# Shift 2 of a DiT block: vector products in 512-column units, part of them beside the first up product

## The chip, the cores and the metric

The kernel runs on one core of a Trainium2 chip. The metric is the device time of one execution in microseconds, as the median of several. One core has TensorE (matrix products into PSUM, eight banks of 512 float32 columns), VectorE, ScalarE, GpSimd and SyncE (SP), which here only issues loads.

## What is computed

One layer of a diffusion transformer with a Fourier mixer, in float32, for 512 tokens of width 2048. A conditioning vector `c` gives six vectors of 2048 numbers, each a product with its own 2048 columns of `w_ada`:

```python
mod_x = (silu(c) @ w_ada + b_ada)[:, None, :]
sh1, sc1, ga1, sh2, sc2, ga2 = split(mod_x, 6, axis=-1)
hx = modulate(x, g_norm_mix, sh1, sc1)      # rmsnorm(x, g) * (1 + scale) + shift
x = x + ga1 * fourier_mix(hx, fno_w_out)    # real part of a 2D FFT, then @ w_out
h2 = modulate(x, g_norm_ffn, sh2, sc2)
x = x + ga2 * (square(relu(h2 @ w_ffn_in)) @ w_ffn_out)    # inner width 8192
return rmsnorm(x, g_final)
```

The change is about how `sh2`, shift 2, is computed. It is first needed for `h2`.

## The kernel before

**Stages.** (1) The normalised tokens are transformed along the sequence and the channels, up to about 110 us. (2) The mix product multiplies the transform by `w_out`: 16 units `(d, q)`, four blocks `d` of 512 output columns by four groups `q` of 512 input channels (`mix_units`, L60). (3) The prelude turns the updated tokens, modulates them, and multiplies them by the first 512 columns of `w_ffn_in`. (4) Fifteen periods follow, each with a piece of the up and down product, and (5) an end.

**The modulation vectors.** 2048 rows of `w_ada` are 16 tiles of 128. A load `("ada", j, k)` brings tile `k` of vector `j`, 128 partitions x 2048 columns (1 MB). VectorE multiplies it by `silu[:, k]`, one scalar per partition, and adds it to an accumulator 128 x 2048 (`gemv`, L788; L807 for the first tile, L811 for the others). What is left is a sum over the 128 partitions, made by TensorE with ones (`row_sums`, L1336, for the gates, `add_share` at L1297 for the others). Gate 1 and scale 2 use `acc_a` one after the other, shift 2 uses `acc_b`. The last five tiles of scale 2 go to TensorE (`gemv_rows`, L1289). A sum that must lie along the partitions is copied by ScalarE (`rows_of`) and turned by TensorE (`turn_rows`, L1305), and VectorE adds the bias (`turned_rows`, L863).

**The mix loop.** For each unit VectorE makes sum and difference of its weights (`mix_sums`, L909 and L912), and then runs two or three products; the list `between` (L62) says how many. After units 5, 9 and 13 it combines a block (L952, L955), and after 7, 9 and 13 it updates x (L964, L968). TensorE runs the products of a unit with plain float32 matmuls (L1403, L1414, L1424, and L1406, L1427 at the last group of a block), each shown as two records. Before unit 6 it makes the column sums of gate 1 (L1339), and scale 2 may begin only behind them, since it overwrites `acc_a`. In unit 15 the five tiles of scale 2 for TensorE lie between the parts (`late_step`, L1448), with the sum of `acc_b` and its turning. The order is gate 1, shift 2, scale 2.

**Loads.** SP issues all of them in one fixed list `units`, into a ring of four slots `raw` of 1 MB each. A load waits until the unit four places ahead is consumed (L396), and everything behind it on SP waits too. The weights of the mix have slots of their own (L385). GpSimd spills xres to memory once x is updated (L443).

**The prelude.** `diag` (L1029) holds the inverse norm of the tokens. For each of 16 tiles `k` TensorE turns four token blocks into a PSUM bank (`turn_tokens`, L1504, four banks, three tiles ahead), ScalarE applies scale and shift and copies the high part (L615, L619), VectorE makes the low part (L1044), and TensorE runs twelve matmuls (L1271 to L1273). A load `("up", i)` is split in halves, high part by ScalarE (L588), low part by VectorE (L1019), into four slots `stp`. Each engine's program order is the order of the code:

```python
for k in range(DT):                       # VectorE
    if k % 2 == 1 and k // 2 + 2 < UPS:
        up_low(k // 2 + 2)
    dve.wait_ge(h2_hi, k + 1)
    # low part of tile k, then h2_lo
```

Of the kernel before, what the change touches and what calls it, by code (L numbers as in the profile page):

```python
# [9 lines left out]
def fourier_ffn_block(nc, x, c, w_ada, vectors, bias_rows, g_final, w_mix, w_mix_first, w_ffn_in, w_ffn_out,  # L10
# [10 lines left out]
    P = 128  # L21
# [39 lines left out]
    others = [("ada", j, k) for j in (GATE1, SHIFT2, SCALE2) for k in range(DT)]  # L61
    between = [3] + [2] + [3] * 11 + [2] + [3] + [LATE]  # L62
    assert sum(between) == len(others)
    runs, mix_after = [], []
    for i, w in enumerate(mix_units):
        runs.append(others[:between[i]])
        others = others[between[i]:]

        mix_after.append(len(units) - SHIFT_LAST * (i == 0))
        units += [("up", 0)] * (i == len(mix_units) - 1) + runs[-1]  # L70
# [17 lines left out]
    MODS_READY = MODS1 + 3  # L88
    units += up_units[1:]
    UNROLLED = 4  # L90
    GATE2_AT = (9, HS, HS + 3, HS + 6)
# [34 lines left out]
    def prelude_slot(m):  # L126

        return (m + (2 if m < 2 else 3)) % SLOTS
# [38 lines left out]
    with ExitStack() as ctx:  # L167
# [114 lines left out]
        gemv_step = sem("gemv_step")  # L282
        col_sum = sem("col_sum")
# [53 lines left out]
        def _(sp):  # L337
            def unit_source(w, chunk):
# [6 lines left out]
                if w[0] == "ada":  # L345
                    return ada_v[:, w[2], w[1] * D:(w[1] + 1) * D]
                if w[0] == "up":
                    return up_v[:, UK * w[1]:UK * (w[1] + 1), bass.ds(chunk * CH, CH)]
# [3 lines left out]
            def consumed(w):  # L352

                if w in pe_order:
                    return gemv_pe, pe_order.index(w) + 1
                if w[0] == "ada":
                    return gemv_step, ada_order.index(w) + 1
# [70 lines left out]
        def _(pool):  # L428
            pool.dma_start(w0[:, :], w_mix_first).then_inc(w0_in, 16)

            for i in range(2):
                if i == 0:
                    pool.wait_ge(shift_added, 1)
                else:
                    pool.wait_ge(col_sum, 3)
# [13 lines left out]
            pool.wait_ge(col_sum, 4)  # L449
# [4 lines left out]
        def _(act):  # L454
# [42 lines left out]
            def rows_of(i):  # L497
# [9 lines left out]
                if i >= 1:  # L507
# [3 lines left out]
                                     banks[:, (4, 5, 5, 3, 1)[i], 0:width], ACT.Copy)\  # L511
# [71 lines left out]
            def up_high(m):  # L583
# [3 lines left out]
                act.wait_ge(w_used, MU - 1 if m < 2 else MU if m in (2, 5) else MU + m - 2)  # L587
# [6 lines left out]
            rows_of(3)  # L594
# [11 lines left out]
            rows_of(4)  # L606

            act.wait_ge(mod_step, MODS_READY)
            for k in range(DT):
                if k % 2 == 1 and k // 2 + 2 < UPS:  # L610
                    up_high(k // 2 + 2)
# [3 lines left out]
                nc.scalar.activation(hmod[:, k % 2, :], banks[:, 4 + k % 4, :], ACT.Identity,  # L615
# [109 lines left out]
            act.wait_ge(col_sum, 4)  # L725
# [27 lines left out]
        def _(dve):  # L753
# [34 lines left out]
            def gemv(j, k):  # L788
# [9 lines left out]
                if k == 0:  # L798
                    if j == SHIFT2:
                        dve.wait_ge(chan_sum, 2 * GROUPS)  # L800
                    elif j in (SCALE2, GATE2):
                        dve.wait_ge(col_sum, {SCALE2: 1, GATE2: 3}[j])
# [191 lines left out]

            def run_gemvs(n, first=0, last=DT):
                for _, j, k in runs[n][first:last]:
                    gemv(j, k)
# [26 lines left out]
            up_low(0)  # L1024
            up_low(1)
# [8 lines left out]
            turned_rows(SHIFT2, 0)  # L1034
            dve.wait_ge(rows_turned, 5)
# [4 lines left out]
            for k in range(DT):  # L1040
                if k % 2 == 1 and k // 2 + 2 < UPS:
                    up_low(k // 2 + 2)
                dve.wait_ge(h2_hi, k + 1)
                nc.vector.tensor_tensor(acts[:, k, 1, :], hmod[:, k % 2, :], acts[:, k, 0, :].bitcast(F32),  # L1044
                                        ALU.subtract).then_inc(h2_lo, 1)

# [221 lines left out]
        def _(pe):  # L1268
# [179 lines left out]
            def late_step(i):  # L1448
                if i == 1:
                    pe.wait_ge(gemv_step, SCALE1_STEPS + SHIFT1_STEPS + 2 * DT)  # L1450
                    add_share(3, acc_b, True).then_inc(col_sum, 1)
                elif i == 3:
                    turn_rows(3, 0)
# [45 lines left out]
            def turn_tokens(k):  # L1499

                if k >= 4:
                    pe.wait_ge(hmod_done, k - 3)
                for t in range(TT):
                    mm = nc.tensor.matmul(banks[:, 4 + k % 4, P * t:P * (t + 1)],  # L1504
# [5 lines left out]
            LEAD = 3  # L1510
            gemv_rows(SCALE2, DT - 2)
            gemv_rows(SCALE2, DT - 1)
            pe.wait_ge(gemv_step, SCALE1_STEPS + SHIFT1_STEPS + 3 * DT - LATE)
# [3 lines left out]
            turn_rows(4, 2)  # L1517
# [3 lines left out]
            def up_step(slot, m, first):  # L1521

                for kk in range(2):
                    k = 2 * m + kk
                    if first:
                        if k + LEAD < DT:
# [75 lines left out]
            pe.wait_ge(gemv_step, SCALE1_STEPS + SHIFT1_STEPS + 4 * DT - LATE)  # L1602
# [88 lines left out]
```

## Time and profile before

| | us |
|---|---|
| median of 3 runs | 1662.5 (1661.98 to 1663.88) |
| profiled execution, its time | 1665.92 |
| span of its trace | 1664.1 |
| TensorE matmuls busy | 1605.1 |
| VectorE busy | 1265.8 |
| ScalarE busy | 551.4 |

The difference between a span and its time lies outside the instructions. Times within the trace count from the start of the span. The mix units 1 to 15 run from about 137 to 302 us, the prelude from 310 to about 368. The page gives the chain of work that ended last; a timeline has every instruction with its start, and in brackets the idle time before it with what ended it. Matmuls overlap, so that their pitch, from one start to the next, says more than their duration.

### The profile page before, as it was taken

What the parts mean: (1) busy time and instruction counts of PE and PEld (TensorE: products, weight loads), DVE (VectorE), ACT (ScalarE), POOL (GpSimd) and SP (SyncE); (2) the same over time, 40 slices, a digit from 0 to 9 for tenths busy, and PEclk for the clock granted to TensorE, in tenths of its full rate; (3) what the DMA queues carried; (4) which work ended last, traced back from release to release, by engine and by line L of the source; (5) the groups of instructions that cost most, each with busy time, mean ns of one, the idle gap of its engine ahead of it and who ended that gap; (6) DMA issues with size and microseconds to landing.
All of it is one profiled execution on the core that took longest, in us unless ns stands there. A gap on an engine that the chain in (4) does not pass through costs nothing.

```text
span 1664.1 us, 18341 instructions
## 1 busy us (share of the span) xinstructions
PE 1605.1 (96%) x6989; PEld 1232.4 (74%) x6989; DVE 1265.8 (76%) x1152; ACT 551.4 (33%) x678; POOL 16.8 (1%) x30
## 2 busy tenths in 40 slices
PE   6899989899999999999999999999999999999995
PEld 5663333588888888888888888888888888888874
DVE  6739998448888888886868686777777777777777
ACT  5410002353233333333333333333333333333333
POOL 0000000100000000000000000000000000000000
PEclk9999999999999999999999999999999999999998
DMA  9999998713535344332323333333333323232342
GB/s 354 365 391 357 413 350 347 286 51 109 195 117 187 129 174 139 139 127 81 122 94 108 101 101 101 101 101 101 101 102 100 113 89 126 76 126 77 126 177 102
DMA packets 94923, 272.65 MB, mean 164 GB/s; under 512 B 4332, under 2 KB 5660, under 8 KB 80924
## 3 DMA queue, kind: packets, MB, share of 16 engines
q1 hardware_dynamic: 91616, 249.91, 41.9%
q0 software_dynamic: 3120, 22.07, 3.7%
q8 instruction: 30, 0.49, 0.1%
q14 instruction: 13, 0.11, 0.0%
q10 hardware_dynamic: 144, 0.07, 0.0%
HBM read 263.64 MB, written 8.39 MB: 163 GB/s over the span
## 4 chain that ended last, share of the span: by engine, by line
PE 81%; DVE 13%; DMA 3%; issue 2%; ACT 1%; SPq 0%; ACTq 0%; DVEq 0%
PE banks L1271 15%; PE banks L1272 15%; PE banks L1273 15%; PE banks L1571 11%; PE banks L1573 11%; PE banks L1575 11%; DVE acc_a L811 4%; DVE acc_b L811 2%; DVE mixw L909 1%; DMA raw<-in_w_ada 1%; PE banks L1504 1%; PE banks L1289 1%; DMA gate_w<-in_w_ada 1%; DMA raw<-in_w_ffn_out 0%; DMA xres<-in_x 0%
## 5 line engine op out<-in xcount | busy, mean ns | idle before, releaser
L1101 DVE TENSOR_TENSOR stp<-raw,stp 128x1024 fp32r<-128x1024 f32 x330 | 402.3, 1223 | 156.6 <-ACT stp L668 153.7
L668 ACT ACTIVATE stp<-raw 128x1024 fp32r<-128x1024 f32 x330 | 343.2, 1054 | 524.0 <-PE banks L1273 234.0
L1271 PE MATMUL banks<-acts,stp 128*128 128x512 f32 x1024 | 399.6, 390 | 0.0
L1272 PE MATMUL banks<-acts,stp 128*128 128x512 f32 x1024 | 398.4, 389 | 0.0
L1273 PE MATMUL banks<-acts,stp 128*128 128x512 f32 x1024 | 398.4, 389 | 0.0
L1571 PE MATMUL banks<-stp,hid 128*128 128x512 f32 x840 | 326.9, 389 | 0.1
L1573 PE MATMUL banks<-stp,hid 128*128 128x512 f32 x840 | 326.8, 389 | 0.0
L1575 PE MATMUL banks<-stp,hid 128*128 128x512 f32 x840 | 326.8, 389 | 0.0
L1122 DVE TENSOR_TENSOR dacc<-dacc,banks 128x1024 f32<-128x1024 f32 x202 | 245.6, 1216 | 14.3 <-PE banks L1575 14.3
L1273 PEld LDWEIGHTS banks<-acts,stp 128*128 128x128 f32 x1024 | 192.2, 188 | 39.9
L1271 PEld LDWEIGHTS banks<-acts,stp 128*128 128x128 f32 x1024 | 192.2, 188 | 39.8 <-DVE stp L1101 0.4
L1272 PEld LDWEIGHTS banks<-acts,stp 128*128 128x128 f32 x1024 | 192.3, 188 | 39.5
L1571 PEld LDWEIGHTS banks<-stp,hid 128*128 128x128 f32 x840 | 157.7, 188 | 33.2 <-DVE stp L1101 0.5
L1575 PEld LDWEIGHTS banks<-stp,hid 128*128 128x128 f32 x840 | 157.7, 188 | 32.7
L1573 PEld LDWEIGHTS banks<-stp,hid 128*128 128x128 f32 x840 | 157.6, 188 | 32.7
L811 DVE SCALAR_TENSOR_TENSOR acc_a<-raw,silu,acc_a 128x2048 f32<-128x2048 f32 x31 | 72.8, 2349 | 13.2 <-DMA raw<-in_w_ada 6.5
L646 ACT ACTIVATE hid<-hsum 128x512 fp32r<-128x512 f32 x45 | 28.5, 633 | 138.1 <-DVE hsum L1064 93.6
L1403 PE MATMUL banks<-mixw,fe 128*128 128x512 f32 x128 | 64.7, 629 | 8.6 <-DVE mixw L912 7.5
L1414 PE MATMUL banks<-mixw,fd 128*128 128x512 f32 x128 | 61.7, 606 | 0.0
L1077 DVE TENSOR_TENSOR raw<-raw 128x1024 f32<-128x1024 f32 x30 | 36.7, 1223 | 32.6 <-DMA raw<-in_w_ffn_out 32.6
L1052 DVE TENSOR_TENSOR sq<-sq 128x1024 f32<-128x1024 f32 x32 | 37.8, 1222 | 30.4 <-ACT sq L634 30.4
L646 ACT ACTIVATE hid<-sq 128x512 fp32r<-128x512 f32 x60 | 37.4, 624 | 68.9 <-DVE sq L1061 62.4
(181 smaller groups left out, 1219.7 us busy)
## 6 DMA issues: line engine op xcount, KB each, us to landing
raw<-in_w_ada SPq DMA_DIRECT2D x80, 1024.0 KB, 7.9
raw<-in_w_ffn_in SPq DMA_DIRECT2D x64, 1024.0 KB, 6.3
raw<-in_w_ffn_out SPq DMA_DIRECT2D x64, 1024.0 KB, 5.1
mixw<-in_w_mix SPq DMA_DIRECT2D x16, 1024.0 KB, 9.9
gate_w<-in_w_ada POOLq DMA_DIRECT2D x16, 1024.0 KB, 5.3
xres<-in_x SPq DMA_DIRECT2D x4, 1024.0 KB, 9.3
xmix_d<-xres POOLq DMA_DIRECT2D x4, 1024.0 KB, 11.1
xmix<-xmix_d SPq DMA_DIRECT2D x4, 1024.0 KB, 7.9
```

The lines of the kernel that those rows point to most:

```text
L646: nc.scalar.activation(hid[:, a, :, 0, :], quarters[a], ACT.Copy).then_inc(h_hi, 1)
L668: nc.scalar.activation(stp[:, slot, 0, :, :], source.rearrange("p (a n) -> p a n", a=2), ACT.Copy).then_inc(w_hi, 1)
L811: ins = nc.vector.scalar_tensor_tensor(acc[:, :], source, silu[:, k:k + 1], acc[:, :], ALU.mult, ALU.add)
L1101: nc.vector.tensor_tensor(stp[:, slot, 1, :, :], source.rearrange("p (a n) -> p a n", a=2), stp[:, slot, 0, :, :].bitcast(F32), ALU.subtra ...
L1122: nc.vector.tensor_tensor(dst, dst, banks[:, b:b + 2, :], ALU.add).then_inc(d_read, 1)
L1271: nc.tensor.matmul(bank, w_hi_ap, m_hi, start=first, stop=False)
L1272: nc.tensor.matmul(bank, w_hi_ap, m_lo, start=False, stop=False)
L1273: return nc.tensor.matmul(bank, w_lo_ap, m_hi, start=False, stop=last)
L1403: mm = nc.tensor.matmul(bank, fe[:, 2 * q + i, tok], mixw[n % MIX_SLOTS][:, i, :], start=(q == 0 and i == 0), stop=False, skip_group_check ...
L1571: nc.tensor.matmul(banks[:, b + tt, :], hid[:, q, kk, 0, tok], stp[:, slot, 0, kk, :], start=(kk == 0 and q not in (2, 3, 6)), stop=False, ...
L1573: nc.tensor.matmul(banks[:, b + tt, :], hid[:, q, kk, 0, tok], stp[:, slot, 1, kk, :], start=False, stop=False, skip_group_check=True)
L1575: mm = nc.tensor.matmul(banks[:, b + tt, :], hid[:, q, kk, 1, tok], stp[:, slot, 0, kk, :], start=False, stop=kk == HALF_T - 1, skip_group ...
```

## The change

Shift 2 is no longer loaded by tiles of 2048 columns. A unit `("shift2", b, q)` brings the 512 columns of block `b` for four of the 16 tiles, again 1 MB, and VectorE makes four products of 512 columns from it, each waiting for the one before (`shift2_unit`). Sixteen units make shift 2, block by block. The first seven stand in the mix loop behind scale 2's eleven tiles; gate 1 and scale 2 move up, and units 5 to 14 of the loop have two products each. The other nine units run on VectorE in the prelude, one after the low part of each of tiles 0 to 8, and their loads stand in the list between those of the up weights. The sum over the partitions is made per block by four matmuls with a single column of ones (`shift2_sums`), whose result is already along the partitions: the row copy and turning for shift 2 are gone. VectorE adds the bias block by block (`shift2_mods`) before tiles 0, 4, 8 and 12, and ScalarE waits for it there. The sums use PSUM bank 7, so the turned tokens have three banks and a lead of two tiles. Two up loads, four halves, are split before the last update of x, where it was one load; in the prelude the halves come one later.

```diff
@@ -58,8 +58,11 @@
     mix_units = [(d, q) for d in range(DB) for q in range(GROUPS)]
-    others = [("ada", j, k) for j in (GATE1, SHIFT2, SCALE2) for k in range(DT)]
-    between = [3] + [2] + [3] * 11 + [2] + [3] + [LATE]
+    early_shift2 = 7
+    shift2 = [("shift2", b, q) for b in range(DB) for q in range(DT // UK)]
+    others = [("ada", j, k) for j in (GATE1, SCALE2) for k in range(DT)]
+    others[-LATE:-LATE] = shift2[:early_shift2]
+    between = [3, 2, 3, 3, 3, 2] + [2] * 9 + [LATE]
     assert sum(between) == len(others)
@@ -85,9 +88,10 @@
     MODS1 = 5
-    MODS_READY = MODS1 + 3
-    units += up_units[1:]
+    MODS_READY = MODS1 + 2
+    units += shift2[early_shift2:10] + [("up", 2)] + shift2[10:14] + [("up", 3)] + shift2[14:]
     UNROLLED = 4
+    TURNS = 3
     GATE2_AT = (9, HS, HS + 3, HS + 6)
@@ -125,7 +129,7 @@
-        return (m + (2 if m < 2 else 3)) % SLOTS
+        return (m + 3) % SLOTS
@@ -344,6 +349,9 @@
                     return ada_v[:, w[2], w[1] * D:(w[1] + 1) * D]
+                if w[0] == "shift2":
+                    first = SHIFT2 * D + COLS * w[1]
+                    return ada_v[:, UK * w[2]:UK * (w[2] + 1), first:first + COLS]
                 if w[0] == "up":
@@ -353,6 +361,8 @@
                     return gemv_pe, pe_order.index(w) + 1
+                if w[0] == "shift2":
+                    return col_step, UK * (shift2.index(w) + 1)
                 if w[0] == "ada":
@@ -432,7 +442,7 @@
                 else:
-                    pool.wait_ge(col_sum, 3)
+                    pool.wait_ge(col_sum, 2)
                 nc.gpsimd.memset(acc_a[:, :], 0.0).then_inc(acc_zero, 1)
@@ -584,14 +594,15 @@
                 act.wait_ge(raw_full[u % RAW], filled[u])
-                act.wait_ge(w_used, MU - 1 if m < 2 else MU if m in (2, 5) else MU + m - 2)
+                act.wait_ge(w_used, MU - 2 if m < 4 else MU + m - 3)
                 nc.scalar.activation(stp[:, prelude_slot(m), 0, :, :],
...
             up_high(1)
-            rows_of(3)
+            up_high(2)
+            up_high(3)
             act.wait_ge(x_updated, DB - 1)
@@ -603,16 +614,18 @@
             nc.scalar.activation(rms[:, 1, :], mean[:, 1, :], ACT.Sqrt).then_inc(rms_done, 1)
-            rows_of(4)
+            rows_of(3)
...
             for k in range(DT):
-                if k % 2 == 1 and k // 2 + 2 < UPS:
-                    up_high(k // 2 + 2)
+                if k % 2 == 1 and 4 <= k // 2 + 3 < UPS:
+                    up_high(k // 2 + 3)
+                if k % UK == 0:
+                    act.wait_ge(mod_step, MODS_READY + k // UK + 1)
                 act.wait_ge(h2_turned, k + 1)
...
                     act.wait_ge(h2_lo, k - 1)
-                nc.scalar.activation(hmod[:, k % 2, :], banks[:, 4 + k % 4, :], ACT.Identity,
+                nc.scalar.activation(hmod[:, k % 2, :], banks[:, 4 + k % TURNS, :], ACT.Identity,
                                      scale=mods[:, SCALE2, k:k + 1],
@@ -992,9 +1005,36 @@
+            def shift2_unit(w):
+
+                u = position[w]
+                _, b, q = w
+                acc = acc_b[:, COLS * b:COLS * (b + 1)]
+                dve.wait_ge(raw_full[u % RAW], filled[u])
+                for i in range(UK):
+                    k = UK * q + i
+                    source = raw[:, u % RAW, COLS * i:COLS * (i + 1)]
+                    if k == 0:
+                        nc.vector.tensor_scalar(acc, source, silu[:, 0:1], None, ALU.mult).then_inc(col_step, 1)
+                    else:
+                        dve.wait_ge(col_step, DT * b + k)
+                        nc.vector.scalar_tensor_tensor(acc, source, silu[:, k:k + 1], acc,
+                                                       ALU.mult, ALU.add).then_inc(col_step, 1)
+
+            def shift2_mods(b):
+
+                dve.wait_ge(shift2_sum, b + 1)
+                tiles = slice(UK * b, UK * (b + 1))
+                nc.vector.tensor_tensor(mods[:, SHIFT2, tiles], banks[:, 7, tiles],
+                                        vec_t[:, SHIFT2 * DT + UK * b:SHIFT2 * DT + UK * (b + 1)],
+                                        ALU.add).then_inc(mod_step, 1)
+
             def run_gemvs(n, first=0, last=DT):
-                for _, j, k in runs[n][first:last]:
-                    gemv(j, k)
+                for w in runs[n][first:last]:
+                    if w[0] == "shift2":
+                        shift2_unit(w)
+                    else:
+                        gemv(w[1], w[2])
@@ -1021,8 +1061,8 @@
-            up_low(0)
-            up_low(1)
+            for m in range(4):
+                up_low(m)
             update_pairs()
@@ -1031,18 +1071,20 @@
             dve.wait_ge(rows_turned, 4)
-            turned_rows(SHIFT2, 0)
-            dve.wait_ge(rows_turned, 5)
             turned_rows(SCALE2, 2)
...
             for k in range(DT):
-                if k % 2 == 1 and k // 2 + 2 < UPS:
-                    up_low(k // 2 + 2)
+                if k % 2 == 1 and 4 <= k // 2 + 3 < UPS:
+                    up_low(k // 2 + 3)
+                if k % UK == 0:
+                    shift2_mods(k // UK)
                 dve.wait_ge(h2_hi, k + 1)
...
                                         ALU.subtract).then_inc(h2_lo, 1)
+                if early_shift2 + k < len(shift2):
+                    shift2_unit(shift2[early_shift2 + k])
@@ -1446,11 +1488,6 @@
             def late_step(i):
-                if i == 1:
-                    pe.wait_ge(gemv_step, SCALE1_STEPS + SHIFT1_STEPS + 2 * DT)
-                    add_share(3, acc_b, True).then_inc(col_sum, 1)
-                elif i == 3:
-                    turn_rows(3, 0)
                 gemv_rows(SCALE2, DT - LATE + i - 1)
@@ -1498,23 +1535,32 @@
-                if k >= 4:
-                    pe.wait_ge(hmod_done, k - 3)
+                if k >= TURNS:
+                    pe.wait_ge(hmod_done, k - TURNS + 1)
                 for t in range(TT):
-                    mm = nc.tensor.matmul(banks[:, 4 + k % 4, P * t:P * (t + 1)],
+                    mm = nc.tensor.matmul(banks[:, 4 + k % TURNS, P * t:P * (t + 1)],
                                           xres[:, t, P * k:P * (k + 1)], diag[:, t, :], start=(t == 0), stop=True,
...
-            LEAD = 3
+            def shift2_sums(b):
+
+                pe.wait_ge(col_step, DT * (b + 1))
+                for k in range(UK * b, UK * (b + 1)):
+                    mm = nc.tensor.matmul(banks[:, 7, k:k + 1], acc_b[:, P * k:P * (k + 1)], ones[:, 0:1],
+                                          start=True, stop=True, skip_group_check=True)
+                mm.then_inc(shift2_sum, 1)
+
+            LEAD = TURNS - 1
             gemv_rows(SCALE2, DT - 2)
             gemv_rows(SCALE2, DT - 1)
-            pe.wait_ge(gemv_step, SCALE1_STEPS + SHIFT1_STEPS + 3 * DT - LATE)
+            pe.wait_ge(gemv_step, SCALE1_STEPS + SHIFT1_STEPS + 2 * DT - LATE)
             add_share(1, acc_a).then_inc(col_sum, 1)
...
             turn_tokens(0)
-            turn_rows(4, 2)
+            turn_rows(3, 2)
+            shift2_sums(0)
             for k in range(1, LEAD):
@@ -1523,6 +1569,8 @@
                     if first:
+                        if k % UK == UK - LEAD and k + LEAD < DT:
+                            shift2_sums((k + LEAD) // UK)
                         if k + LEAD < DT:
```

## Rows read from the trace of the kernel before

**Rows 1.** Timeline, TensorE in the mix: start, us, instruction, idle before and releaser.

```profile
184.72 3.60 PE L1339 MATMUL banks<-acc_a,ones 128*128 128x512 f32 x8
...
209.34 1.88 PE L1403 MATMUL banks<-mixw,fe 128*128 128x512 f32 x4
...
218.21 1.88 PE L1403 MATMUL banks<-mixw,fe 128*128 128x512 f32 x4
...
233.40 3.78 PE L1403 MATMUL banks<-mixw,fe 128*128 128x512 f32 x4 [6.16 <-DVE mixw L912]
...
245.01 1.88 PE L1403 MATMUL banks<-mixw,fe 128*128 128x512 f32 x4
...
257.33 1.88 PE L1403 MATMUL banks<-mixw,fe 128*128 128x512 f32 x4
...
284.95 1.96 PE L1403 MATMUL banks<-mixw,fe 128*128 128x512 f32 x4 [0.52 <-DVE mixw L912]
```

**Rows 2.** Windows: stretch, busy us by engine, clock, DMA share, GB/s.

```profile
285.00:309.00 24.00, 19.65 (x86) 5.38 (x86) 10.50 (x13) 6.50 (x15) 3.94 (x6) 0.96 0.80 266
309.00:315.00 6.00, 5.19 (x29) 5.19 (x30) 1.49 (x6) 2.08 (x4) 1.04 (x2) 0.60 1.01 396
315.00:366.00 51.00, 51.00 (x279) 44.07 (x279) 20.37 (x24) 27.24 (x38) 0.00 (x0) 1.00 0.35 132
```

**Rows 3.** Timeline, TensorE in the prelude.

```profile
315.75 0.48 PE L1271 MATMUL banks<-acts,stp 128*128 128x512 f32 x1
...
318.59 1.05 PE L1504 MATMUL banks<-diag,xres 128*128 128x128 f32 x8
...
322.22 1.05 PE L1504 MATMUL banks<-diag,xres 128*128 128x128 f32 x8
```

**Rows 4.** Timeline, VectorE in the mix.

```profile
190.49 1.22 DVE L909 TENSOR_TENSOR mixw<-mixw 128x1024 f32<-128x1024 f32 x1
...
223.73 1.22 DVE L952 TENSOR_TENSOR gated<-gated,banks 128x1024 f32<-128x1024 f32 x1
...
230.87 1.22 DVE L909 TENSOR_TENSOR mixw<-mixw 128x1024 f32<-128x1024 f32 x1
...
233.26 7.25 DVE L811 SCALAR_TENSOR_TENSOR acc_b<-raw,silu,acc_b 128x2048 f32<-128x2048 f32 x3
```

**Rows 5.** Groups of VectorE instructions by form: busy us, mean ns, idle before.

```profile
L811 DVE SCALAR_TENSOR_TENSOR acc_b<-raw,silu,acc_b 128x2048 f32<-128x2048 f32 x15 | 35.2, 2348 | 1.0
...
L882 DVE SCALAR_TENSOR_TENSOR modp<-spec,mods,modp 128x512 fp32r<-128x512 f32 x16 | 10.9, 747 | 1.5 <-ACT modp L519 1.5
...
L1019 DVE TENSOR_TENSOR stp<-raw,stp 128x1024 fp32r<-128x1024 f32 x8 | 9.7, 1224 | 21.2 <-ACT stp L588 21.2
...
L807 DVE TENSOR_SCALAR acc_b<-raw,silu 128x2048 f32<-128x2048 f32 x1 | 1.3, 1287 | 0.0
```

**Rows 6.** Timeline, VectorE in the last update.

```profile
295.31 0.69 DVE L983 TENSOR_TENSOR gated<-gated,banks 128x512 f32<-128x512 f32 x1 [7.33 <-ACT gated L601]
296.03 0.69 DVE L986 TENSOR_TENSOR gated<-gated,banks 128x512 f32<-128x512 f32 x1
```

**Rows 7.** Timeline, TensorE from the last mix unit to the first turn.

```profile
287.89 1.06 PE L1297 MATMUL banks<-acc_b,ones 128*32 128x512 f32 x8
...
298.37 0.66 PE L1305 MATMUL banks<-ident,rows_late 128*128 128x128 f32 x4
...
309.81 2.08 PE L1504 MATMUL banks<-diag,xres 128*128 128x128 f32 x8 [5.16 <-DVE diag L1029]
```

**Rows 8.** Timeline, VectorE at the first tile of the prelude.

```profile
312.98 0.17 DVE L856 SCALAR_TENSOR_TENSOR mods<-mods,vec_t 128x16 f32<-128x16 f32 x1
314.67 0.69 DVE L1044 TENSOR_TENSOR acts<-hmod,acts 128x512 fp32r<-128x512 f32 x1 [1.51 <-ACT acts L619]
```

**Rows 9.** Landing of the load issued at 324.8, and the page's modulation loads.

```profile
DMA to landing us min/median/max: 5.0/5.0/5.0
...
raw<-in_w_ada SPq DMA_DIRECT2D x80, 1024.0 KB, 7.9
```

More of the change, by code:

```diff
@@ L69, in fourier_ffn_block @@
         mix_after.append(len(units) - SHIFT_LAST * (i == 0))
-        units += [("up", 0)] * (i == len(mix_units) - 1) + runs[-1]
+        units += [("up", 0), ("up", 1)] * (i == len(mix_units) - 1) + runs[-1]
     up_units = [("up", q) for q in range(DT // UK)]
@@ L282, in fourier_ffn_block @@
         gemv_step = sem("gemv_step")
+        col_step, shift2_sum = sem("col_step"), sem("shift2_sum")
         col_sum = sem("col_sum")
@@ L447, in _ @@
                 pool.dma_start(gate_w[:, :], ada_v[:, k, GATE2 * D:(GATE2 + 1) * D]).then_inc(gate_in, 16)
-            pool.wait_ge(col_sum, 4)
+            pool.wait_ge(col_sum, 3)
             pool.dma_start(gfin[:, :], g_final.to_broadcast([P, D])).then_inc(gfin_in, 16)
@@ L510, in rows_of @@
                 nc.scalar.activation((rows if i < 3 else rows_late)[:, 0:width],
-                                     banks[:, (4, 5, 5, 3, 1)[i], 0:width], ACT.Copy)\
+                                     banks[:, (4, 5, 5, 1)[i], 0:width], ACT.Copy)\
                     .then_inc(rows_out, 1)
@@ L724, in _ @@
             last_high(1)
-            act.wait_ge(col_sum, 4)
+            act.wait_ge(col_sum, 3)
             nc.scalar.activation(gate[:, :].rearrange("p (a n) -> p a n", a=DB),
@@ L801, in gemv @@
                     elif j in (SCALE2, GATE2):
-                        dve.wait_ge(col_sum, {SCALE2: 1, GATE2: 3}[j])
+                        dve.wait_ge(col_sum, {SCALE2: 1, GATE2: 2}[j])
                     if j in (GATE1, GATE2):
@@ L1601, in _ @@
             pe.wait_ge(h_relu, 2 * CHUNKS)
-            pe.wait_ge(gemv_step, SCALE1_STEPS + SHIFT1_STEPS + 4 * DT - LATE)
+            pe.wait_ge(gemv_step, SCALE1_STEPS + SHIFT1_STEPS + 3 * DT - LATE)
             row_sums(acc_a, 0)
```

## The prediction

> **What bounds the kernel now.** I read the page first: TensorE is busy nearly all the time from about 315 us on, so nothing after that can be gained except by letting it begin earlier. What is in question is the stretch before. The timeline of TensorE through the mix product [rows 1] shows how close two engines run there. A plain mix unit takes TensorE 8.87 us (209.34 to 218.21) and the last of a block of columns 12.32 (245.01 to 257.33), and its pieces follow one another without a gap. VectorE needs 9.6 us for a unit with three products of 2048 columns (2.39 for the sums of the mix weights, then 7.25) [rows 4]. So VectorE leads the chain, but TensorE is only a little behind. It loses time in few places: at 233.40 it has waited 6.16 us, and the matmuls after the wait take 3.78 us where they took 1.88, which is the granted clock at half speed: this unit lasts 11.61 us, 2.74 more than a plain one. Between 257.33 and 284.95, where it waited 0.52, three plain units took 27.6 us, 1.0 more than they need. In all TensorE could reach unit 15 some 10 us earlier, and no more, however much VectorE sheds.
>
> The windows [rows 2] show the other half. From 315 to 366 us, the first up product (the prelude), TensorE is busy all 51 us and VectorE 20.4. One tile takes TensorE 3.63 us (318.59 to 322.22) [rows 3].
>
> **Part 1: the mix product.** Sixteen products of 2048 columns leave it, and seven units of four products of 512 columns come in. A 2048 product costs VectorE 2.45 us in a chain (three in 7.25, of 2.35 each) [rows 4, 5]. A product of 512 columns with a scalar per partition has a row, L882: 0.747 us [rows 5]. Each waits for the one before, and a dependent pair of 512 columns starts 0.72 apart at 0.69 each [rows 6], so 0.03 is added: 0.78 for three of the four. An instruction that waits for nothing starts 0.09 before the end of the one ahead (two of 1.22 and 1.23 us from 230.87 fill 2.39 although their own link adds 0.03) [rows 4], so the last costs 0.66. **A unit is 3.0 us**, 2.73 where the first is a plain multiplication (1.29 against 2.35 at 2048, so about 0.27 less at 512) [rows 5]. The ends: 2.66, if links cost nothing, and 3.2, if each costs the 0.10 of the 2048 products. I take 3.0, since the short pair is the nearer row.
>
> Walk VectorE from unit 6. The column sums of gate 1 end at 188.3 on TensorE [rows 1], as before, and scale 2 uses the same accumulator, so its first product, now moved up to unit 6, waits for them, some 6 us. It (1.4) and one more (2.27) follow, and the sums of unit 7 start at 192.0, later than the 190.49 of before [rows 4]. From there to those of unit 10 took 40.38 us; three 2048 products fewer leave 33.0: 225.1, and TensorE starts unit 10 at 227.6 (2.53 later, as 230.87 to 233.40) where it could at 227.1. From 227.6: 8.87, 12.32, then 8.87 three times end at 275.4; VectorE has unit 13 ready by 250.7, unit 14 at 266.0 (two shift units, combination and update of 7.14 us as 223.73 to 230.87) and unit 15 at 274.4, each just ahead of TensorE. **Unit 15 starts at 275.4 instead of 284.95: 9.5 us gained**, of the 17.6 that VectorE sheds in products (15 at 2.45 and one at 1.3, less five units at 3.0 and two at 2.73); the rest goes into the wait at unit 6 and finds TensorE busy. The loads don't bind: three per 8.87 us is less than four per 9.57.
>
> **Part 2: the end of the mix.** The eight matmuls that add up acc_b and the four turns leave unit 15: 0.88 and 0.59 us at their pitch (durations 1.06 and 0.66) [rows 7], 1.5 gained. Two more halves of up weights (2.4 us of VectorE) come before the last update, hidden in VectorE's wait until 295.31 [rows 6]. The chain over update, squares and diag is the same, and so is TensorE's wait of 5.16 us at half clock behind it (2.08 for what takes 1.05 later) [rows 7, 3]. The row sums of scale 2 turned, four matmuls of one column (eight weight loads) must now come before the first shift: at the 0.11 us per record of a token turn 0.9 us, 0.5 to 2 at half clock; of it 0.7 delays the first tile, since TensorE has one turn less ahead. **Balance at the first tile: 11.0 gained, 0.7 lost.** Its low part on VectorE, before at 314.67 [rows 8], starts at 304.3; call this t.
>
> **Part 3: nine units in the prelude.** Before, TensorE started the first matmuls at 315.75, t + 1.1, and the tenth tile 9 x 3.63 = 32.7 later: t + 33.7 [rows 3, 8]. Now VectorE does, between low parts of 0.61 (0.69 less 0.08): seven units at 3.0 and two at 2.73, 26.5; nine low parts, 5.5; four halves of up weights ahead of tiles 3, 5, 7, 9 at 1.14 (duration 1.22) [rows 5], 4.6. Three things are added. Tiles 4 and 8 begin with the shift of their block: VectorE makes it, ScalarE needs it for tile 4, and VectorE then waits for ScalarE: the same restart as from 312.98 to 314.67, **1.69 us twice** [rows 8]. Ahead of it lie TensorE's one-column sums, queued behind tile 1 or 5, a tile or more early, so not late. The slot for unit 13 is that of the third up block, free only after the half at tile 5 (t + 21.8), and the unit is wanted at t + 25.7; a load of this size in a calm stretch took 5.0 us [rows 9], with its issue 5.3, so **VectorE waits 1.4 us**. SP issues two more loads behind this one, and the next half of up weights comes 0.7 late. Sum 26.5 + 5.5 + 4.6 + 3.4 + 1.4 + 0.7 = 42.1: the tenth tile's low part ends at t + 42.8, against 33.7 before. **9.2 us lost.** TensorE's own work (nine tiles, two sums) would be ready at t + 35.5, so VectorE is the bound here; ScalarE's 2.4 us for a tile with a half of weights fit in a period of 3.6 to 5. After the tenth tile VectorE has only 0.7 us per tile again and TensorE binds: one turn more falls into its path because the lead is two (0.89), and one more group of sums (0.7): 1.6 lost. A lead of two is enough there: turn, scaling, high and low part take about 3.3 us of a tile's 3.63 plus its turn.
>
> The load's landing has both ends: 5.0 as the calm row and 7.9, the median of the modulation loads on the full queue [rows 9]; I take the calm one, since nothing else but two later loads is in flight at t + 22.
> The Trainium skill (DMA: Bandwidth & Descriptors, "Anatomy of one DMA") gives 2.0 us plus bytes at 436 GB/s, fitted on another issuing path, 4.4 us here as an estimate; with it the wait is 0.8 and the sum 0.6 lower. The row of 5.0 us is higher, and I keep it.
>
> **Sum.** Gained 9.5 + 1.5, lost 0.7 + 9.2 + 1.6: **0.5 us lost, no change that can be told**. The profiled execution had a span of 1664.1 and ran 1665.9; the median is 1662.5. The same 0.5 on the median gives **1663.0**. The bounds of the unit move the loss of part 3 by -3.0 and +1.8, those of the landing by up to +2.9.
>
> **The rivals.**
> *Loads bind the prelude (slower).* Ring slots come free one by one, the spill of xres (four loads' worth) goes over the same engines at the start of the prelude, and three loads are issued at once at t + 22. If landing takes 8 us, as it does under load [rows 9], unit 13 waits 4.2 us instead of 1.4, and the up block behind it 1 more: 3.8 us more, 1666.8. It decides from a landing of about 7.5 us on. For it: DMA share 1.01 at 309 to 315 [rows 2]. Against it: 0.35 afterwards.
> *Links cost nothing (slightly faster).* If a dependent product starts as early as a free one, 0.66 instead of 0.78, a unit is 2.66 us; 9 x 0.34 = 3.0 less: 1660.0. Against it stands the pair of [rows 6], 0.72 and not 0.60.
> The Trainium skill (VectorE: DVE Perf Modes, "The DRAIN you can't avoid") says so: a semaphore after each operation costs nothing extra. By that rule the time is that of this rival; the trace differs by 0.12 us a link.
> *VectorE doesn't bind the prelude (faster).* If the restarts at tiles 4 and 8 and the load's wait are covered and TensorE keeps its 3.63 us, of 9.2 some 1.8 stay, for two groups of sums: 1655.6. For it: VectorE is idle 30 of 51 us there [rows 2]. Against it: 26.5 us of units and 10.1 of its present work don't fit in 32.7.
> *Half clock in the prelude (slower).* TensorE now waits up to 1.7 us before tiles 4 and 8. A wait of 0.52 left the clock alone and one of 5.16 halved it [rows 1, 7]. If each of the two halves it as the one before 233.40 did, at 2.74 us, and VectorE's longer period hides half of that, it costs 2.7: 1665.7.
>
> **How the numbers follow.** Forecast 0.49: 1663.0, own range 1660.5 to 1665.8. Loads 0.19, 1666.8. Links 0.13, 1660.0. Not bound 0.10, 1655.6. Half clock 0.09, 1665.7. About 0.2% (3.3 us, below 1659.2 or above 1665.8) is what a measurement of this kernel tells from no change. Faster: not bound, 0.05 of links and 0.04 of the forecast's lower edge, 0.19. Slower: loads, 0.04 of half clock and 0.04 of the forecast's upper edge, 0.27. Same: the rest, 0.54. The range 1658.5 to 1667.5 leaves out "not bound" and the far end of "loads".
>
> **What would show it.** Unit 15's first matmul near 275.4, TensorE without a wait over 1 us from unit 6 on; the first product of scale 2 behind the column sums at 188; the 512 products at 0.75 us each and 0.78 apart; in the prelude VectorE without idle time except about 1.5 us before the low parts of tiles 4 and 8 and before unit 13; waits of TensorE on L1044's operation totalling 8 to 9 us, and the tenth tile near 347. Wrong it would be if unit 13 waited 4 us, if TensorE kept 3.63 us per tile, or if a product took 0.66 or 0.85.

## The result and the profile after

| | before | changed |
|---|---|---|
| median, 12 runs each, us | 1663.06 (1660.31 to 1664.24) | 1665.87 (1664.40 to 1670.29) |
| ratio to before | 1 | 1.0025, 95% interval 1.0015 to 1.0034 |
| the ratio again, 11 further runs | 1 | 1.0008, 0.9997 to 1.0019 |
| span of the profiled execution, us | 1664.1 | 1665.1 |

The change makes the kernel slower by some 1 to 4 us. The first comparison is clear of no change (the quotient of the two medians, 1.0017, lies within its interval too); in the second, the interval takes in no change. The forecast was 0.5 us. Single executions scatter by several microseconds, so one measure inside the trace is used from here on, called **the stretch**: from VectorE's sums for mix unit 5 to its first squares of the hidden layer. Ahead of it, the engines of the two kernels do the same work. It is 198.75 us before (170.12 to 368.87) and 201.59 us after (168.45 to 370.04): 2.84 us longer. In the repeated trace of the same kernel it is 201.56. Behind it the two traces differ by 0.2 us. Each stretch comes from one trace, and that one repeat is all that was measured of its scatter, so differences of a few tenths between the experiments below are not read as effects.

Three pieces make it up. The mix and the update, up to `diag`, went from 138.94 to 127.93 us: 11.0 gained. From `diag` to the first low part, 5.61 became 6.93 (before: 309.06 to 314.67, the latter in [rows 8]; after: 296.38 to 303.31): 1.3 lost. From there to the squares, 54.2 became 66.7: 12.5 lost.

The timeline of TensorE through the mix, for [rows 1] (start, us, instruction, idle before with what ended it):

```profile
183.06 3.60 PE L1381 MATMUL banks<-acc_a,ones 128*128 128x512 f32 x8
...
207.68 1.88 PE L1445 MATMUL banks<-mixw,fe 128*128 128x512 f32 x4
...
216.55 1.88 PE L1445 MATMUL banks<-mixw,fe 128*128 128x512 f32 x4
...
225.89 1.98 PE L1445 MATMUL banks<-mixw,fe 128*128 128x512 f32 x4 [0.31 <-DVE mixw L925]
...
234.87 1.88 PE L1445 MATMUL banks<-mixw,fe 128*128 128x512 f32 x4
...
247.18 1.88 PE L1445 MATMUL banks<-mixw,fe 128*128 128x512 f32 x4
...
273.80 1.88 PE L1445 MATMUL banks<-mixw,fe 128*128 128x512 f32 x4
```

The first three lines are 1.7 us earlier than before, because this execution reached unit 5 that much sooner. The wait of 6.16 us and the unit at half clock are gone, a wait of 0.31 is left, and unit 15 begins 90.74 us behind the column sums instead of 100.23.

VectorE in unit 6 and the forms of its new products, for [rows 4, 5]:

```profile
186.69 1.29 DVE L820 TENSOR_SCALAR acc_a<-raw,silu 128x2048 f32<-128x2048 f32 x1 [6.27 <-PE banks L1381]
...
190.35 1.22 DVE L922 TENSOR_TENSOR mixw<-mixw 128x1024 f32<-128x1024 f32 x1
```
```profile
L1021 DVE SCALAR_TENSOR_TENSOR acc_b<-raw,silu,acc_b 128x512 f32<-128x512 f32 x60 | 45.0, 751 | 3.2 <-DMA raw<-in_w_ada 1.3
...
L1018 DVE TENSOR_SCALAR acc_b<-raw,silu 128x512 f32<-128x512 f32 x4 | 1.9, 479 | 0.0
```

VectorE in the prelude, for [rows 8]. Between the lines shown it isn't idle:

```profile
301.60 0.16 DVE L1028 TENSOR_TENSOR mods<-banks,vec_t 128x4 f32<-128x4 f32 x1 [1.12 <-PE banks L1551]
303.31 0.69 DVE L1084 TENSOR_TENSOR acts<-hmod,acts 128x512 fp32r<-128x512 f32 x1 [1.56 <-ACT acts L632]
303.92 3.11 DVE L1021 SCALAR_TENSOR_TENSOR acc_b<-raw,silu,acc_b 128x512 f32<-128x512 f32 x4
306.95 0.68 DVE L1084 TENSOR_TENSOR acts<-hmod,acts 128x512 fp32r<-128x512 f32 x1
...
320.35 0.69 DVE L1084 TENSOR_TENSOR acts<-hmod,acts 128x512 fp32r<-128x512 f32 x1 [1.51 <-ACT acts L632]
...
330.46 3.11 DVE L1021 SCALAR_TENSOR_TENSOR acc_b<-raw,silu,acc_b 128x512 f32<-128x512 f32 x4 [1.29 <-DMA raw<-in_w_ada]
335.62 1.23 DVE L1059 TENSOR_TENSOR stp<-raw,stp 128x1024 fp32r<-128x1024 f32 x1 [2.05 <-ACT stp L598]
...
342.25 0.69 DVE L1084 TENSOR_TENSOR acts<-hmod,acts 128x512 fp32r<-128x512 f32 x1 [1.51 <-ACT acts L632]
```

A unit of four products lasts 3.11 us and the next low part begins 3.03 after its start, so VectorE has a full queue from the first tile to the tenth. Its waits there are the two restarts of 1.51 us (tiles 4 and 8), 1.29 for the load of unit 13, and 2.05 for a half of up weights. ScalarE's list of waits names what was behind the last:

```profile
ACT stp L598 <- DMA raw<-in_w_ffn_in: 10.6, 1, 10.6
```

TensorE, which had no wait in the prelude before, now waits for the low parts (us in all, how many times, the longest):

```profile
PE banks L1313 <- DVE acts L1084: 5.9, 4, 3.4
```

### The profile page after: what moved, and what is told of

Same layout as the page of the kernel before. It is cut to its first block, busy times and chain, and to the rows that moved or that the text cites. A ratio compares the mean times of both kernels' runs of the same rounds, so it can differ in the third digit from the quotient of the medians.

```text
span 1665.1 us, 18425 instructions
## 1 busy us (share of the span) xinstructions
PE 1608.1 (97%) x7009; PEld 1238.5 (74%) x7009; DVE 1274.4 (77%) x1203; ACT 551.5 (33%) x677; POOL 16.8 (1%) x30
## 4 chain that ended last, share of the span: by engine, by line
PE 88%; DVE 7%; DMA 2%; ACT 1%; issue 1%; SPq 0%; POOL 0%; ACTq 0%; DVEq 0%
PE banks L1313 15%; PE banks L1315 15%; PE banks L1314 15%; PE banks L1619 11%; PE banks L1623 11%; PE banks L1621 11%; PE banks L1445 3%; PE banks L1456 2%; DVE acc_b L1021 1%; PE banks L1466 1%; DVE acc_a L824 1%; DMA raw<-in_w_ada 1%; PE banks L1331 1%; DMA raw<-in_w_ffn_in 1%; DMA xres<-in_x 0%
```

## The experiments

The theory: VectorE's queue in the prelude sets the end, so each of its waits and products that is taken away comes off the time, until TensorE binds. The rivals: the loads alone, TensorE's half clock, or the lead of two tiles. The stretch of each run:

| kernel | stretch, us | ratio to before, 95% interval |
|---|---|---|
| before | 198.75 | 1 |
| changed, first and repeated | 201.59, 201.56 | 1.0025 (1.0015 to 1.0034), 1.0008 (0.9997 to 1.0019) |
| e1, up blocks later in the list | 201.69 | 1.0007 (0.9994 to 1.0020) |
| e2, bias a tile earlier | 199.18 | 1.0000 (0.9984 to 1.0016) |
| e3, e1 and e2 | 197.75 | 0.9994 (0.9982 to 1.0005) |
| e4, one product of four | 195.22 | 0.9985 (0.9967 to 1.0002) |
| e5, two units in unit 6 | 200.11 | 1.0004 (0.9991 to 1.0018) |
| e6, e2 and halves earlier | 199.32 | 0.9998 (0.9987 to 1.0009) |
| e7, before with lead two | 199.24 | 1.0008 (0.9993 to 1.0023) |
| e8, e2, e5, e6 and early sums | 195.62 | 0.9991 (0.9981 to 1.0001) |
| e10, e8 with a better order of loads | 194.42 | 0.9976 (0.9965 to 0.9986) |
| e11, two loads swapped | 203.44 | one run |

**Is it the clock? The changed kernel again (e9).**

> The changed kernel once more, unaltered, beside the two below on one chip. What is asked is how much of its stretch (201.59 us from VectorE's sums of unit 5 to its first squares) is TensorE's clock, which stood at half speed for two spells in its first trace. If the waits of VectorE set the end, the waits of VectorE repeat to 0.1 us and the stretch is 201 to 202 again wherever the half-speed spells fall; if the clock does, the stretch moves by over 1 us. Time 2 to 4 us above the kernel before.

Up to the tenth low part, the waits of VectorE came back to within 0.04 us: 1.30, 2.01, 1.51 twice.

```profile
318.45 0.69 DVE L1084 TENSOR_TENSOR acts<-hmod,acts 128x512 fp32r<-128x512 f32 x1 [1.51 <-ACT acts L632]
328.56 3.11 DVE L1021 SCALAR_TENSOR_TENSOR acc_b<-raw,silu,acc_b 128x512 f32<-128x512 f32 x4 [1.30 <-DMA raw<-in_w_ada]
333.69 1.23 DVE L1059 TENSOR_TENSOR stp<-raw,stp 128x1024 fp32r<-128x1024 f32 x1 [2.01 <-ACT stp L598]
340.31 0.69 DVE L1084 TENSOR_TENSOR acts<-hmod,acts 128x512 fp32r<-128x512 f32 x1 [1.51 <-ACT acts L632]
```

The spells at half speed fell otherwise. In the first trace one spell of about 3.4 us lay around tile 7; here it was about 6.8 us, and the one at the start lasted until 2.7 us behind the start of the first low part instead of 1.0 (granted clock 0.50 in both). The stretch moved by 0.03. The spell around tile 7 is not what sets the end of the changed kernel: TensorE waits less instead (4.2 us in all, not 5.9). This does not clear the spell at the start. It covered the first one-column sums in both traces, and e2 below shows what that costs.

**Is it the lead of two? (e7)**

```diff
-                if k >= 4:
-                    pe.wait_ge(hmod_done, k - 3)
+                if k >= 3:
+                    pe.wait_ge(hmod_done, k - 2)
...
-            LEAD = 3
+            LEAD = 2
```

The banks are then taken as `k % 3`, on TensorE and on ScalarE.

> The kernel before with only the turned tokens changed: three banks and a lead of two tiles. Theory 1 (a lead of two suffices, one turn only moves from ahead of the first tile to among the tiles, and before the first tile it was in the path): stretch 198.75 plus 0 to 0.5 us, no change in time. Theory 2 (ScalarE and VectorE can't make a tile within one lead): TensorE waits at each odd tile, stretch plus 3 us or more.

The stretch is 0.5 longer, and TensorE waits 0.2 us for a low part, once. Two tiles of lead are enough as long as VectorE keeps up, as theory 1 said.

**The products (e4).** Here each unit of the prelude makes its first product only, so that shift 2 stays incomplete.

```diff
-                for i in range(UK):
+                alone = shift2.index(w) >= early_shift2
+                for i in range(1 if alone else UK):
```

> Changed kernel that leaves out three of the four products of each of the nine units in the prelude (their shift is then incomplete); loads, sums and waits stay. Theory 1 (VectorE bound by the products): 9 units of 3.03 become 0.7 each, VectorE falls under TensorE's 3.63 us per tile; what stays is sums on TensorE and what the load of unit 13 and the restarts still cost. At least 7 us less than the changed kernel: 1656 to 1659. Theory 2 (loads and restarts are the bound, not the products): less than 4 us less, 1662 or more.

6.4 us off the stretch, somewhat less than theory 1 wanted. The median, 1660.28, is above its 1659 too. Removing 21 us of VectorE's work uncovered the next waits: the halves of up weights.

```profile
DVE stp L1060 <- ACT stp L598: 11.1, 4, 5.0
DVE acts L1085 <- ACT acts L632: 7.9, 8, 1.6
DVE acc_b L1022 <- DMA raw<-in_w_ada: 3.6, 2, 3.1
```

**The restarts (e2).**

```diff
-                if k % UK == 0:
-                    shift2_mods(k // UK)
+                if k == 0:
+                    shift2_mods(0)
...
+                if k % UK == UK - 1 and k + 1 < DT:
+                    shift2_mods(k // UK + 1)
                 if early_shift2 + k < len(shift2):
```

> Changed kernel with shift2_mods of tiles 4, 8 and 12 moved one tile earlier in VectorE's order, behind the low part of tiles 3, 7 and 11. The sums they need are made by TensorE ahead of its tiles 2, 6 and 10. Theory 1 (VectorE's queue sets the end): the two restarts of 1.51 us before the low parts of tiles 4 and 8 go, 3 us less: about 1663. Theory 2 (VectorE now waits for TensorE's sums instead): an idle time of VectorE before L1028's operation of up to 1.5 us, time near 1665. Theory 3 (the restarts are hidden): no change, 1666.

Theory 1 held, though the stretch shows only 2.4 of the 3.0 us. From the first low part to the tenth VectorE takes 40.67 us instead of 43.70, which is all of the 3.0. Two things beside it, both of TensorE's clock, moved the rest. The spell at half speed at the start ended earlier in this trace (at 303.1), the first one-column sums took 1.11 us instead of 1.71, and `diag` to first low part took 6.34 instead of 6.93: 0.6 gained that isn't the edit's. And a spell of some 7 us covered all of tile 7, whose twelve matmuls took 5.3 us where they take 2.9 at full speed. Now that VectorE was 3 us sooner, TensorE came late to the tenth tile by it: from the tenth low part to the squares it took 24.23 us instead of 23.03, 1.2 lost. In the changed kernel such a spell was hidden; here it isn't.

```profile
302.81 1.11 PE L1553 MATMUL banks<-ones,acc_b 128*128 128x1 f32 x8
...
338.33 0.80 PE L1315 MATMUL banks<-acts,stp 128*128 128x512 f32 x1 [3.26 <-DVE acts L1084]
...
343.62 1.29 PE L1543 MATMUL banks<-diag,xres 128*128 128x128 f32 x8
```

The bias now lies behind tile 3 without a wait, and the low part of tile 4 comes right behind the unit:

```profile
317.44 0.69 DVE L1084 TENSOR_TENSOR acts<-hmod,acts 128x512 fp32r<-128x512 f32 x1
318.04 0.15 DVE L1028 TENSOR_TENSOR mods<-banks,vec_t 128x4 f32<-128x4 f32 x1
318.11 3.10 DVE L1021 SCALAR_TENSOR_TENSOR acc_b<-raw,silu,acc_b 128x512 f32<-128x512 f32 x4
321.13 0.68 DVE L1084 TENSOR_TENSOR acts<-hmod,acts 128x512 fp32r<-128x512 f32 x1
```

**The loads (e1, e11, e3).** In e1 the up blocks go later in the list.

```diff
-    units += shift2[early_shift2:10] + [("up", 2)] + shift2[10:14] + [("up", 3)] + shift2[14:]
+    units += shift2[early_shift2:11] + [("up", 2)] + shift2[11:14] + [("up", 3)] + shift2[14:]
```

> Changed kernel with the third up block's load one place later (behind unit 10) and the fourth behind unit 13, so that unit 13 no longer waits for the slot of the third up block. Theory 1 (VectorE's queue in the prelude sets the end): its wait before unit 13 (1.3 us) and before the half of up weights at tile 7 (2.05 us) go, some 3 us: about 1663, no change against the kernel before. Theory 2 (another load comes late instead: the third up block is now issued at the first tile, under the spill of xres): a wait of 1 to 3 us turns up before the half at tile 3, and the time stays near 1666. Theory 3 (TensorE's half clock, not VectorE, makes the loss): the time falls by less than 1 us.

Theory 2 held: the waits only moved. The trace has no spell at half speed behind the first tile, and still the same stretch, which bears out e9. The third up block, now loaded under the spill, costs 2.03 us at tile 3, and the fourth costs 1.17:

```profile
313.86 1.23 DVE L1059 TENSOR_TENSOR stp<-raw,stp 128x1024 fp32r<-128x1024 f32 x1 [2.03 <-ACT stp L598]
...
333.50 1.23 DVE L1059 TENSOR_TENSOR stp<-raw,stp 128x1024 fp32r<-128x1024 f32 x1 [1.17 <-ACT stp L598]
```

In e11 the fourth block stands ahead of unit 13.

```diff
-    units += shift2[early_shift2:10] + [("up", 2)] + shift2[10:14] + [("up", 3)] + shift2[14:]
+    units += shift2[early_shift2:10] + [("up", 2)] + shift2[10:13] + [("up", 3)] + shift2[13:]
```

> Changed kernel with the load of the fourth up block ahead of unit 13's instead of behind it. In the changed kernel unit 13's load landed 5 us after its issue and cost VectorE 1.3 us, the up block's, issued 0.4 us later, landed after 8.9 and cost 2.05. Theory 1 (what is second in a batch lands some 3.5 us later): the two waits trade places: about 4.5 us before unit 13 and none at tile 7, stretch 202 to 203. Theory 2 (the block is slow by its own kind, not by its place): unit 13's wait stays at 1.3 and the up block's falls by 0.4 at most, stretch near 201.

```profile
334.58 3.12 DVE L1021 SCALAR_TENSOR_TENSOR acc_b<-raw,silu,acc_b 128x512 f32<-128x512 f32 x4 [5.58 <-DMA raw<-in_w_ada]
```

The wait before unit 13 became 5.58 and the one at tile 7 went, as theory 1 wanted, with 1.1 us more than it said. It is mostly the place in the batch that makes a load late. In the changed kernel the three loads issued at 325.2 to 326.2 (unit 13, the up block, unit 14) landed after 5.2, 8.9 and 11.0 us. Here (the up block, unit 13, unit 14, at 325.1 to 326.0) it was 6.7, 9.1 and 11.2. But the block, now first, took 1.5 us longer than unit 13's load did in that place, which neither theory had and which accounts for the 1.1. Why it did is open; this is one trace of each order.

e3 has both edits, e1's and e2's.

> Both edits, the order of loads and the earlier bias. Theory 1: the two gains add, 6.3 us of VectorE's 9.9 us behind TensorE go, the rest stays as products: 1660 to 1661, faster than the kernel before by 2 to 3 us. If TensorE's waits and half clock (theory 3) were the cause, or one wait took the place of the other, at most one of the gains: 1663 to 1665.

3.8 us off the changed kernel's stretch, less than the 6.3 wanted, since e1's order only moves its waits: 2.0 and 0.3 us remain before the halves. The median of 1662.43 is 0.9 under that of before and the interval takes in no change; theory 1 missed the size. It is still more than e2 and e1 gave one by one (2.4 and none).

**Two units in the wait of unit 6 (e5).**

```diff
-    others[-LATE:-LATE] = shift2[:early_shift2]
-    between = [3, 2, 3, 3, 3, 2] + [2] * 9 + [LATE]
+    others[-LATE:-LATE] = shift2[2:early_shift2]
+    others[DT:DT] = shift2[:2]
+    between = [3, 2, 3, 3, 3, 2, 4] + [2] * 8 + [LATE]
```

with `early_shift2 = 9` and the loads in the prelude as `shift2[9:12] + [("up", 2)] + shift2[12:] + [("up", 3)]`.

> Changed kernel with nine units in the mix instead of seven: the first two stand in unit 6, ahead of scale 2's first product, where VectorE waited 6.3 us for the column sums of gate 1. Seven units stay in the prelude. The stretch from VectorE's sums of unit 5 to its first squares is 198.75 us before and 201.59 in the changed kernel. Theory 1 (VectorE is bound in the prelude, idle at unit 6): the two units, 5.3 us, fill the wait, unit 15 starts as early as in the changed kernel, and 6 us go from the prelude: stretch 195.5 to 196.5, time about 5 us under the changed kernel and 2 to 3 under the kernel before. Theory 2 (loads are too late at unit 6, or unit 15 comes later because the mix has no slack): VectorE still idles there and adds the units to the mix: stretch 200 or more.

In the mix it went as theory 1 said: the units fill the wait, and `diag` comes 127.69 us behind the sums of unit 5, against 127.93. But only 1.5 us came off the stretch, 1.2 of them behind `diag`, where 6 were wanted. The slot of the third up block is still freed ahead of tile 5, whatever the number of units, so the fourth block still lands at the same time: ScalarE waits 10.7 us for it. The last half then waits 3.57 us for TensorE's slot, because TensorE had waited 3.5 and then run most of tile 7 at half clock. The miss is mine: I had counted the products and not the chain of slots. As in e2, with VectorE's queue shorter the spell at half speed is in the path; how much of the 3.57 is its share was not measured.

**The halves earlier (e6), on top of e2.**

```diff
+                if k in (4, 6, 8):
+                    up_low(k // 2 + 3)
```

and the same for `up_high`, in place of the odd tiles 5, 7 and 9.

> The kernel with the bias one tile earlier (stretch 199.18 us), and with the halves 5, 6 and 7 of the up weights split right behind the low part of tiles 4, 6 and 8, instead of ahead of that of tiles 5, 7 and 9. The slot of the third up block is free some 3 us earlier, for the load of unit 13. Theory 1 (the fixed order of loads behind that slot makes the waits of 1.2 and 2.0 us): both go, stretch near 196, time 1660 to 1661. Theory 2 (ScalarE now waits for TensorE to free the slot of weights, so VectorE waits for ScalarE instead): stretch 198 to 200.

Theory 2: the wait for unit 13 is gone, but VectorE waits 1.16, 2.58 and 0.58 us for the halves, and the stretch is that of e2.

**All of it (e8, e10).** e8 takes e2, e5, e6 and also makes the sums of the first block ahead of `diag` instead of behind the turned rows:

```diff
+            pe.wait_ge(y_read, DB + 1)
+            shift2_sums(0)
             pe.wait_ge(diag_ready, 1)
```

> Changed kernel with all: two units in the wait of unit 6, bias one tile earlier, halves of up weights behind tiles 4, 6 and 8, and the one-column sums of the first block made before diag, in TensorE's wait. Theory 1 (VectorE's waits and products were all that kept TensorE from 3.63 us per tile): stretch near 190 us, TensorE waits under 2 us in the prelude, time 8 us or so under the kernel before, 1655 to 1656. Theory 2 (TensorE's clock or the loads under the spill hold it back): stretch 193 or more, 1658 and above.

The early sums take `diag` to first low part from 6.93 to 5.72 us. The stretch, 195.62, missed its 190 and lies where theory 2 put it. ScalarE waits 6.8 us for the fourth block, so the loads were at work; the granted clock was full from 301 us, 0.4 behind the start of the first low part. e10 puts that block ahead of unit 15:

```diff
-    units += shift2[9:12] + [("up", 2)] + shift2[12:] + [("up", 3)]
+    units += shift2[9:12] + [("up", 2)] + shift2[12:15] + [("up", 3)] + shift2[15:]
```

> The kernel with all edits (stretch 195.62 us), with the load of the fourth up block ahead of that of unit 15. Both are issued together when the third up block's slot is free, and ScalarE waited 6.8 us for the fourth block there. Theory 1 (the second of two loads issued together lands 2.5 to 3.5 us after the first, and the fourth block is wanted first): the block comes 2 to 3 us earlier, VectorE's wait of 2.0 us for its half goes, unit 15 is just in time; stretch 193.5 to 194.5, time 3 us or more under the kernel before. Theory 2 (unit 15 is now late instead): a wait for the load ahead of it of 1 to 2 us, stretch near 195.5.

```profile
330.18 1.23 DVE L1062 TENSOR_TENSOR stp<-raw,stp 128x1024 fp32r<-128x1024 f32 x1 [0.63 <-ACT stp L599]
331.57 3.11 DVE L1024 SCALAR_TENSOR_TENSOR acc_b<-raw,silu,acc_b 128x512 f32<-128x512 f32 x4 [0.17 <-DMA raw<-in_w_ada]
```

As theory 1 said: 0.63 and 0.17 us are left of the two waits, the stretch is 194.42, and the median 1659.62 stands against 1663.97 of before on the same chip, a ratio of 0.9976 (0.9965 to 0.9986). That is 4.3 us in the stretch and in the median alike. This version beats both kernels, by 0.2 to 0.3%.

## Why the prediction came out as it did

**The mix: right.** Unit 15 was to start 9.5 us earlier, because TensorE and not VectorE would bind. Against the column sums of gate 1 it starts 9.49 earlier (100.23 to 90.74). The wait for those sums was foretold as 6 us and is 6.27. `diag` is 11.01 us earlier within the stretch, foretold 11.0.

**The unit: right.** 3.0 us was the price, from L882's 0.747 and the dependent pair; it is 3.03, with 0.751 for a product and 0.78 from the start of one to the start of the next that waits for it. The rival "links cost nothing" falls with it: four dependent products last 3.11 us where four at 0.66 and a tail of 0.09 would last 2.7. The Trainium skill (VectorE: DVE Perf Modes, "The DRAIN you can't avoid"), from a measurement of eight copies, has a semaphore after each operation cost nothing extra. This trace doesn't agree where the next operation waits on it: 0.78 with the wait, 0.67 from the last product to the low part behind it, which doesn't wait for it.

**The first tile: 0.6 short.** The one-column sums were put at 0.9 us, of which 0.7 would be felt. They took 1.71, at half clock (the window from 299 to 302 us has a granted clock of 0.50), and the piece is 1.3 us longer. With most of them at full clock, in e2, they took 1.11, and the piece was 0.7 longer than before, as forecast. The bound of 2 us at half clock stood in the text; I took the other end although [rows 7] showed the clock at half just ahead. e8 shows that the 1.2 us can be avoided.

**The prelude: right in kind, 1.7 short.** The tenth low part ended at t + 44.4; the forecast had 42.8. The restarts (1.66 from start to start, foretold 1.69, with 1.51 of it idle) and the load of unit 13 (1.29, foretold 1.4) were right. The term that was mis-sized is the half of up weights at tile 7: 0.7 in the sum, 2.05 measured. The 0.7 goes with a landing some 2.7 us behind unit 13's (an estimate from the prediction's own times); it landed 4.1 behind (325.6 + 8.9 against 325.2 + 5.2). e11 shows that this is mostly a matter of the place in the batch. The tail behind the tenth tile, 1.6 in the forecast, is the 1.8 that is left.

One sign came out otherwise: TensorE's waits for the low parts were to total 8 to 9 us and total 5.9. Part of what was lost went into the clock instead: tile 7's twelve matmuls took 4.4 us where tile 4's took 2.9.

**The rivals.** "Loads bind" was right in its place and wrong in its price: unit 13 waited 1.3 us, not 4.2; the block behind it, for which the rival added 1 us, was what came late, by 1.35. "VectorE doesn't bind" was refuted by the full queue, and e4, which takes most of the products away, comes 6.4 us below the changed kernel, where the rival was put 7.4 below the forecast. "Half clock" was right that the clock falls, though at tile 7 and not at tiles 4 and 8, and wrong that this costs: e9. Its share around tile 7 was all hidden, because VectorE was the later of the two; in e2, where VectorE was 3 us sooner, 1.2 us of it came out. The price that it did have was at the first sums, which the rival didn't name.

So the sum, +0.5, was 2.3 us short of the stretch's +2.84: 0.6 for the sums, 1.35 for one load, and some 0.4 of small gaps. Of the chances given, that of slower by over 0.2% was 0.27, and it rested mostly on the load of unit 13. The measured 1665.87 lies just past the 1665.8 that was named as the edge of no change, and between the prices of "half clock" (1665.7) and "loads" (1666.8); that it came so near to them is luck, since neither the 4.2 us before unit 13 nor the half clock among the tiles was what was felt.

## What to carry to other kernels

Work moved off a saturated engine is worth only the distance to the next one, and where it goes it competes with whatever the same engine must deliver there: 17.6 us of VectorE's work shed in the mix (the prediction's count) brought 9.5, and the 26.5 put into the prelude cost 10.7 up to the tenth tile. In a ring of slots served in one fixed order, look for the slot that is freed last and at what is queued behind it: here the loads issued at its release landed one after the other, and the second set the longest wait. Where a small sum is needed by another engine, put it a tile ahead of its use: in e2, moving one bias line took 3.0 us out of VectorE's queue. And a spell at half clock that costs nothing while TensorE is ahead starts to cost once the other engine is made faster.

## What the runs showed of the hardware that was not expected

- Executions of one and the same front end differ: the sums of unit 5 began between 165.93 and 171.40 us after the start of the span in the thirteen traces, and at 168.45 and 166.55 in the two of the changed kernel. That alone is 5.5 us of scatter, more than the change itself. Of the 2.2 us between the two spans of the changed kernel, 1.9 lie ahead of unit 5 and 0.03 in the stretch.
- Three 1 MB loads issued within 1 us landed after 5.2, 8.9 and 11.0 us, and after 6.7, 9.1 and 11.2 with the first two exchanged (e11). The Trainium skill (DMA: Bandwidth & Descriptors, "Anatomy of one DMA") has a fit for loads that GpSimd issues; it gives, as estimates, 4.4 us for the first and 2.4 more for each further one at its rate. In the trace the first takes 0.8 more, the second lands 4.1 us behind it and the third 2.7 behind the second.
- One-column matmuls are not cheap for TensorE: four of them, eight records, took 0.95 us at full clock and 1.71 at half, nearly as much as the turn of a whole tile of tokens (1.05 and 2.08).
- TensorE's half-speed spell in the middle of the prelude came in five of the eleven traces with the change in them, each time with one long wait of TensorE before tile 7: 3.37 us (changed, and e9), 3.26 (e2), 3.50 (e5), 5.32 (e11). In the six others (e1, e3, e4, e6, e8, e10) no single wait between two tiles was over 2.4 us, and from 310 us on the granted clock stayed full. The spell lasted 3.4 to 7 us, and two traces of the same kernel had one of 3.4 and one of 6.8.
